# The gate's multiplication by u on GpSimd, and the setup's transfers in the weight queue

## What was changed

The gate takes two steps for each of four heads of a half: `sgu` = spatial matmul times weight plus bias, and `yab` = `sgu` times u. Before, VectorE does both, with one `sgu` buffer. After, VectorE does the first into one of three buffers, and GpSimd does the second in `gate_times`, which stands between the transfers in GpSimd's program. In the first pass the rows of half B, the pooling weights and the spatial bias rows move from SyncE's queue into GpSimd's, the order of the transfers there changes, and the statistics of half B come after all four pooling matmuls of A; ScalarE copies those four banks before it squares B's rows. At the end of the second layer the rows of the next tile are normed two at a step, so that none are left for after the loop.

```diff
--- before.py
+++ after.py
@@ -138,7 +138,7 @@
         rs = [sb("rs%d" % j, [128, SUB], F32) for j in range(2)]
         nf = [sb("nf%d" % j, [128, SUB], F32) for j in range(NNF)]
         rf = [sb("rf%d" % j, [128, SUB], F32) for j in range(NRF)]
-        sgu = sb("sgu", [128, SUB], F32)
+        sgu = [sb("sgu%d" % j, [128, SUB], F32) for j in range(3)]
         vg = [sb("vg%d" % j, [128, 512], F32) for j in range(4)]
         a_sub = sb("a_sub", [128, 4, 32 + SUB], F32)
         pa = sb("pa", [128, 16 + SUB], F32)
@@ -176,7 +176,7 @@
         ring_full = [sem("ring_full%d" % j) for j in range(RING)]
         side_full = [sem("side_full%d" % j) for j in range(2)]
         x_in = [[sem("x_in%d%d" % (j, k)) for k in range(KD // 2)] for j in range(3)]
-        x_s_in = sem("x_s_in")
+        x_s_in, x_first = sem("x_s_in"), [sem("x_first%d" % k) for k in range(KD // 2)]
         y_out = [[sem("y_out%d%d" % (j, k)) for k in range(KD)] for j in range(4)]
         small_in, state_in, bs_in = sem("small_in"), sem("state_in"), sem("bs_in")
         wsp_in, wpool_in = sem("wsp_in"), sem("wpool_in")
@@ -236,6 +236,12 @@
         def evicted(key):
 
             return bank_free[G[key] % NBANK], G[key] // NBANK + 1
+
+        def rows_in(sub, k):
+
+            if sub.q == 1:
+                return x_first[k // 2], 16
+            return x_in[sub.xj][k // 2], 16 * (sub.q // 3 + (sub.xj != 1))
 
         def col(c):
             return smallp[:, c:c + 1]
@@ -396,9 +402,11 @@
                         stats(i, B, 1)
                 bA = block_ready(8)
                 pool_in(i, A, bA, (0, 1))
-                if l == 0:
+                if late:
                     stats(i, B, 1)
                 pool_in(i, A, bA, (2, 3))
+                if i == 0:
+                    stats(i, B, 1)
                 bU = block_ready(8)
                 gate_u(i, A, bU)
                 if i == 0:
@@ -537,7 +545,7 @@
                     if sub.sample:
                         e.wait_ge(x_s_in, 16)
                     else:
-                        e.wait_ge(x_in[sub.xj][k // 2], 16 * (sub.q // 3 + 1))
+                        e.wait_ge(*rows_in(sub, k))
                 else:
                     e.wait_ge(*evicted(("f2", i - which, 1, sub.s, k)))
                 e.activation(out=sf[k % 4][:, :n], in_=xs[sub.xj][:, k, :n], func=AF.Square).then_inc(sq_done, 1)
@@ -661,16 +669,20 @@
                     gate_v(i, A, 2)
                     gate_v(i, A, 3)
                     if not late:
+                        for g in range(4):
+                            pool_in(i, A, g)
                         for k in range(KD):
                             square(i, B, 1, k)
                     table("abs_reciprocal_sqrt_and_small")
                     gate_root(i, A)
-                    pool_in(i, A, 0)
+                    if late:
+                        pool_in(i, A, 0)
                     root(i, B, 1)
                     for g in range(1, 4):
                         affine(i, B, 1, 2 * g - 2)
                         affine(i, B, 1, 2 * g - 1)
-                        pool_in(i, A, g)
+                        if late:
+                            pool_in(i, A, g)
                     affine(i, B, 1, 6)
                     affine(i, B, 1, 7)
                     gate_norm(i, A)
@@ -771,10 +783,8 @@
                         if ahead and fb == 2 and sub is A and fc == 8:
                             root(i + 1, nxt, 1)
                         if ahead and fb == 3 and sub is B:
-                            affine(i + 1, nxt, 1, fc - 12)
-                if ahead:
-                    for k in range(4, 8):
-                        affine(i + 1, nxt, 1, k)
+                            affine(i + 1, nxt, 1, 2 * (fc - 12))
+                            affine(i + 1, nxt, 1, 2 * (fc - 12) + 1)
                 if l == 0:
                     for k in range(KD):
                         square(i + 1, A, 1, k)
@@ -923,17 +933,13 @@
                 l, n, cn, nch = i % DEPTH, sub.n, sub.cn, sub.nch
                 b = G[("sp", i, sub.s, hh)] % NBANK
                 done = 4 * sub_no(i, sub.s) + hh
-                if done:
-                    e.wait_ge(yb_done, done)
+                if done > 2:
+                    e.wait_ge(yb_done, done - 2)
                 e.wait_ge(*full(("sp", i, sub.s, hh)))
-                e.scalar_tensor_tensor(out=sgu[:, :n].rearrange("p (c t) -> p c t", c=nch),
+                e.scalar_tensor_tensor(out=sgu[done % 3][:, :n].rearrange("p (c t) -> p c t", c=nch),
                                        in0=ps[b][:, :n].rearrange("p (c t) -> p c t", c=nch), scalar=col(C_GV + l * 4 + hh),
                                        in1=Bt[:, l * 4 + hh, 0:cn].unsqueeze(1).to_broadcast([128, nch, cn]),
                                        op0=ALU.mult, op1=ALU.add).then_inc(bank_free[b], 1)
-                e.wait_ge(*evicted(("sp", i, sub.s, hh)))
-                e.wait_ge(*evicted(("u", i, sub.s, hh)))
-                e.tensor_tensor(out=yab[:, 4 + hh, sub.c0:sub.c0 + n], in0=sgu[:, :n], in1=u_t[:, hh, sub.c0:sub.c0 + n],
-                                op=ALU.mult).then_inc(yb_done, 1)
 
             def residual(key, sub, m, gate):
 
@@ -1127,12 +1133,10 @@
                         if ahead and fb == 0:
                             sum_up(i + 1, nxt, 1, sub.s * 4 + fc)
                         if ahead and fb == 3 and sub is B:
-                            norm_rows(i + 1, nxt, 1, fc - 12)
+                            norm_rows(i + 1, nxt, 1, 2 * (fc - 12))
+                            norm_rows(i + 1, nxt, 1, 2 * (fc - 12) + 1)
                     if i == 0:
                         modulation(1, 4 + fb)
-                if ahead:
-                    for k in range(4, 8):
-                        norm_rows(i + 1, nxt, 1, k)
                 for sub, m in f2_order(subs, range(2)):
                     channel(i, 1, sub, m)
                 if i == 0:
@@ -1206,6 +1210,16 @@
                 else:
                     diff.then_inc(pair_done, 1)
 
+            def gate_times(i, sub):
+
+                n = sub.n
+                for hh in range(4):
+                    done = 4 * sub_no(i, sub.s) + hh
+                    e.wait_ge(*evicted(("sp", i, sub.s, hh)))
+                    e.wait_ge(*evicted(("u", i, sub.s, hh)))
+                    e.tensor_tensor(out=yab[:, 4 + hh, sub.c0:sub.c0 + n], in0=sgu[done % 3][:, :n], in1=u_t[:, hh, sub.c0:sub.c0 + n],
+                                    op=ALU.mult).then_inc(yb_done, 1)
+
             def load_ada(l, j):
                 if not on_side(l, j):
                     load_k(w_ada, l, j)
@@ -1231,19 +1245,26 @@
 
                 late = l == 0 and i > 0
                 second = Sub(i // DEPTH, 1)
-                if i == 0:
+                load_k(w_in, l, 0)
+                if i == 0:
+
+                    for k in range(KD // 2):
+                        e.dma_start(out=xs[1][:, 2 * k:2 * k + 2, :],
+                                    in_=x_p[:, 1, 2 * k * SUB:(2 * k + 2) * SUB].rearrange("p (k t) -> p k t", k=2)).then_inc(x_first[k], 16)
                     e.dma_start(out=WTraw, in_=wspT_d.rearrange("p (a t) -> p a t", t=128)).then_inc(wsp_in, 16)
                     e.dma_start(out=maskb[:, :], in_=maskt_d[:, :]).then_inc(wsp_in, 16)
-                load_k(w_in, l, 0)
                 if late:
                     e.wait_ge(fin_done, 8 * (fin_no(i - 1, 0) + 1))
                 load_k(w_in, l, 1)
                 if i == 0:
+                    e.dma_start(out=wpraw, in_=wpool_d.rearrange("p (l t) -> p l t", l=DEPTH)).then_inc(wpool_in, 16)
+                    for l1 in range(DEPTH):
+                        e.dma_start(out=bsr[l1], in_=bsrow_d[l1:l1 + 1, :].partition_broadcast(128)).then_inc(bs_in, 16)
                     load_ada(0, 4)
                     load_ada(0, 5)
                 if late:
-                    for k in range(KD // 2):
-                        e.wait_ge(x_in[second.xj][k], 16 * (second.q // 3 + 1))
+                    for k in range(0, KD, 2):
+                        e.wait_ge(*rows_in(second, k))
                 for j in range(2):
                     if i < DEPTH:
                         load_k(w_out, l, j)
@@ -1257,14 +1278,22 @@
                 if i == 0:
                     load_ada(0, 6)
                 if i == 0 or len(subs) > 2:
+                    gate_times(i, subs[0])
                     pool_pair(i, subs[1])
                 if i == 0:
-                    for j in range(7, 10):
-                        load_ada(0, j)
+                    load_ada(0, 7)
+                    gate_times(0, subs[1])
+                    load_ada(0, 8)
+                    load_ada(0, 9)
                 for fb in range(4):
                     load_k(w_ff1, l, fb)
-                    if fb == 0 and (i > 0 or len(subs) > 2):
+                    if fb == 0 and i > 0:
+                        if len(subs) == 2:
```

(11 more changed lines are left out.)

## What the kernel has to compute

```python
def spatial_gating(u, v, w_s, b_s):        # per chunk of 128 positions, 4 head groups
    mixed = einsum('hts,bnshc->bnthc', tril(w_s), v) + b_s
    return u * mixed

def trunk_layer(x, c, ...):
    sh1, sc1, g1, sh2, sc2, g2 = split(silu(c) @ w_ada + b_ada, 6)
    h = rms_norm(x, norm_mix_g) * (1 + sc1) + sh1
    z = h @ w_in
    a, u, v = z[:512], gelu(z[512:1024]), layer_norm(gelu(z[1024:]))
    ya = pool_mixer(a)                     # trailing means of 2/4/8/16, minus the token, per-group linear
    yb = spatial_gating(u, v, w_spatial, b_spatial)
    x = x + g1 * (concat(ya, yb) @ w_out)
    h2 = rms_norm(x, norm_ffn_g) * (1 + sc2) + sh2
    return x + g2 * (square(relu(h2 @ w_ff1)) @ w_ff2)

y = rms_norm(trunk_layer(trunk_layer(x)), final_norm_g)
```

## Baseline

| what | value |
|---|---|
| time, median of 3 (lowest to highest) | 4972.46 us (4906.55 to 5402.38) |
| the profiled execution's own time | 4910.05 us |
| its span, on the slowest core | 4908.3 us |
| TensorE busy | 4783.9 us (97%) |
| VectorE busy | 2557.7 us (52%) |
| ScalarE busy | 1854.1 us (38%) |
| GpSimd busy | 227.3 us (5%) |
| TensorE's waits for sums on VectorE (line 301) | 49.8 us in 13 times, longest 28.0 |
| TensorE's waits for `w_ada`, ring and side (line 289) | 25.1 and 7.7 us |
| TensorE's waits for gate products (line 355) | 6.4 us in 2 times |

### Its profile

How to read it: one execution, slowest core, us unless ns; L and a number is a source line. 1 busy time by engine, 2 the same in 40 slices (tenths; PEclk the granted TensorE clock), 3 DMA queues, 4 the chain that set the end, 5 groups by cost and what they waited for, 6 DMA issues and landing times.

```text
span 4908.3 us, 71479 instructions; the slowest of 8 cores (4882.7 to 4908.3 us)
## 1 busy us (share of the span) xinstructions
PE 4783.9 (97%) x24197; PEld 2209.2 (45%) x24197; DVE 2557.7 (52%) x4096; ACT 1854.1 (38%) x3078; POOL 227.3 (5%) x404
## 2 busy tenths in 40 slices
PE   4999999999999999999999999999999999999998
PEld 2444444444444444444444444444444444444444
DVE  3526456373554636446473544736456373563734
ACT  4315234162432524244252433525244262442522
POOL 0000000000000000000000000000000000000000
PEclk8999999999999999999999999999999999999999
DMA  7686444434444344534445344453434434344242
GB/s 149 124 148 133 90 103 86 103 70 85 112 81 105 73 78 108 107 69 87 69 104 120 78 77 95 88 112 76 74 100 86 103 73 84 88 88 87 66 77 63
DMA packets 84066, 456.44 MB, mean 93 GB/s; under 512 B 11264, under 2 KB 11520, under 8 KB 37120
## 3 DMA queue, kind: packets, MB, share of 16 engines
q0 software_dynamic: 52128, 377.81, 41.0%
q1 hardware_dynamic: 31584, 74.07, 4.3%
HBM read 761.79 MB, written 38.47 MB: 163 GB/s over the span
## 4 chain that ended last, share of the span: by engine, by line
PE 83%; DVE 6%; DMA 5%; issue 3%; ACT 3%; DVEq 0%; SPq 0%; POOL 0%; ACTq 0%; POOLq 0%
PE ps L367 36%; PE ps L377 34%; PE ps L355 6%; PE ps L315 2%; DMA xs<-x_p 2%; PE ps L307 2%; PE ps L325 2%; DMA ring<-w_ff 1%; DVE sgu L929 1%; DVE acc L830 1%; ACT h L574 1%; DMA ring<-w_in 1%; DVE st L899 1%; DVE Z L935 1%; DVE xs L945 1%
## 5 line engine op out<-in xcount | busy, mean ns | idle before, releaser
L377 PE MATMUL ps<-Z,ring 128*128 128x512 bf16 (+1 forms) x8704 | 1796.0, 368 | 4.9 <-DMA ring<-w_ff 4.9
L367 PE MATMUL ps<-h,ring 128*128 128x512 bf16 (+1 forms) x8704 | 1796.7, 368 | 2.3 <-DVE xs L945 0.8
L367 PEld LDWEIGHTS ps<-h,ring 128*128 128x128 bf16 x8704 | 817.9, 98 | 970.6 <-issue 6.3
L377 PEld LDWEIGHTS ps<-Z,ring 128*128 128x128 bf16 x8704 | 816.6, 98 | 972.2 <-issue 9.8
L632 ACT ACTIVATE rf<-ps 128x512 f32<-128x512 f32 x1088 | 615.8, 573 | 1651.0 <-PE ps L367 1604.0
L957 DVE TENSOR_TENSOR Z<-rf 128x512 bf16<-128x512 f32 x1088 | 713.2, 664 | 886.3 <-ACT rf L632 885.7
L945 DVE SCALAR_TENSOR_TENSOR xs<-ps,mod,xs 128x512 f32<-128x512 f32 (+1 forms) x816 | 580.7, 720 | 1086.7 <-PE ps L377 1080.3
L543 ACT ACTIVATE sf<-xs 128x512 f32<-128x512 f32 (+1 forms) x680 | 390.0, 603 | 938.7 <-DVE xs L945 656.8
L355 PE MATMUL ps<-Z,ring 128*128 128x512 bf16 (+1 forms) x2176 | 456.9, 371 | 10.9 <-DVE Z L935 6.4
L574 ACT ACTIVATE h<-nf,mod,gm 128x512 bf16<-128x512 f32 (+1 forms) x544 | 401.2, 785 | 111.5 <-DVE nf L839 109.8
L839 DVE TENSOR_TENSOR nf<-xs,rs 128x512 f32<-128x512 f32 (+1 forms) x544 | 339.5, 662 | 69.0 <-ACT rs L557 56.9
(11 more groups left out here) (64 smaller groups left out, 1314.4 us busy)
## 6 DMA issues: line engine op xcount, KB each, us to landing
ring<-w_ff POOLq DMA_DIRECT2D x256, 1024.0 KB, 8.4
ring<-w_in POOLq DMA_DIRECT2D x48, 1024.0 KB, 8.3
xs<-x_p SPq DMA_DIRECT2D x64, 512.0 KB, 10.9
y_fm<-xs SPq DMA_DIRECT2D x128, 256.0 KB, 2.4
ring<-wo_fold POOLq DMA_DIRECT2D x28, 1024.0 KB, 5.1
xs<-w_ada POOLq DMA_DIRECT2D x18, 1024.0 KB, 12.8
ring<-w_ada POOLq DMA_DIRECT2D x6, 1024.0 KB, 18.3
ring<-w_out POOLq DMA_DIRECT2D x4, 1024.0 KB, 28.2
```

Source lines behind the costliest of these rows:

```text
L367: ins = e.matmul(ps[b][:, :sub.n], blk[:, k, c:c + 128], h[:, k, sub.c0:sub.c0 + sub.n], start=k == 0, stop=k == KD - 1)
L377: ins = e.matmul(ps[b][:, :sub.n], blk[:, fc, c:c + 128], hid[:, fc, sub.c0:sub.c0 + sub.n], start=fc == 0, stop=fc == 15)
```

## Measured

Run time stayed within half a per cent, down by 0.49%.

| | before | after |
|---|---|---|
| time, median of 20 | 4907.53 us | 4886.05 us |
| fastest of 20 | 4904.97 us | 4873.94 us |
| ratio, with its 95% interval | | 0.9951 (0.9941 to 0.9962) |
| the profiled execution's own time; span of its slowest core | 4910.05; 4908.3 us | 4877.78; 4876.0 us |

So the change is worth 24 us of 4907 by the ratio, and 31 us by the fastest executions. Executions in which one half of the chip ran at a visibly lower clock are left out of the ratio; of the 14 that are left after the change, five lie 12 to 32 us above the fastest, while those of before lie closer together.

A forecast was written before the change was run, and what follows sets the result against it. TensorE was taken as the bound over most of the span, with gains only in the setup. From the profiled 4908 us, 24 won, 1 to 3 given back and 3 to 5 won made 4882 us, range 4860 to 4918.

The forecast's parts named there:

- the main term: Setup: moving half B's rows ahead in the weight queue shortens TensorE's wait for their statistics; 24 us won.
- Gate u starts near 69 us instead of 93, after a wait of about 6 us: Setup: rows land near 58.5 us, the statistics wait shrinks from 28 to about 6 us, gate u starts 24 us earlier.
- The `w_ada` block may give back 1 to 3 us: Setup, behind gate u: the ada weight block may take back 1 to 3 us of the gain.
- A shorter cold start may win: Together with less waiting on VectorE for banks and sums, a shorter cold start may win 3 to 5 us.
- Moving the product buys next to nothing: Long stretch, 700 to 4840 us: VectorE's multiplications by u are not on TensorE's path; nothing counted for moving them.
- The slower case: GpSimd's products hold up weight transfers, 4 us in each of 16 passes, with the setup's gain lost: 4972 us.

The follow-up runs named there:

- the setup part: Kernel before with moved transfers, bank copies before squares and statistics after all four pooling matmuls; gate and norm as before: ratio 0.9953, fastest 4885.44 us.
- the gate alone: Kernel before with the gate's product on GpSimd and three sgu buffers; setup as before: ratio 0.9975, fastest 4893.0 us.

## Review

### Why the prediction was right, and where its terms were off

Forecast were 4882 us (4860 to 4918) with 94% for a change of under 2%; measured were 4886 us, a ratio of 0.9951. The time came out within the range and on the side that was forecast. The sum took 26 us off the span of the profiled execution: 24 for the setup, 1 to 3 given back, 3 to 5 from shorter waits and a shorter cold start. The spans of the two profiled executions differ by 32.3 us. On their slowest cores 22.5 of these lie ahead of gate u of half A, 2.8 in the rest of the first pass, 0.1 in the passes between and 6.9 in the last tile. So the main term was right; the last tile was not in the sum, and its 6.9 us are about what separates 26 from 32.

**The main cause is the place of one transfer.** Before, the rows of the second half, 2 MB, went behind SyncE's wait for the first `w_in` block, were issued from 45.35 us on and shared full DMA engines with weights that are needed later; their last quarter could be squared at 84.44 us, and TensorE stood still for 28.04 us. ScalarE's squares of the first three quarters in the kernel before:

```profile
59.31 1.15 ACT L543 ACTIVATE sf<-xs 128x512 f32<-128x512 f32 x2 [3.24 <-DMA xs<-x_p]
67.88 1.15 ACT L543 ACTIVATE sf<-xs 128x512 f32<-128x512 f32 x2 [7.43 <-DMA xs<-x_p]
75.38 1.15 ACT L543 ACTIVATE sf<-xs 128x512 f32<-128x512 f32 x2 [6.34 <-DMA xs<-x_p]
```

After, GpSimd issues them from 18.31 us on, ahead of the third `w_in` block, and the last quarter landed at 58.7 us, before ScalarE came to it. With the transfers moved and every order of work left as before, the kernel took 0.9951 of the time before (0.9936 to 0.9966); with the new order of copies and statistics on top of that, 0.9953. With the rows on SyncE's queue and only that order changed, it took 4904.33 us against 4904.97 at best, and the statistics came at 85.5 us instead of 86.9. So the place of the transfers is shown to be the cause, and the order is shown not to be; that of all the moved transfers it is the rows' that counts is read from the trace, where the 28.04 us end some 2.5 us after the last of them could be squared. The Trainium skill, "DMA: Bandwidth & Descriptors", section "Issuing engines are not separate DMA queues", says that transfers from different issuing engines run on the same DMA engines and interleave. The trace of before agrees: with a DMA share of 1.01 from 60 to 88 us, the quarters of the rows landed at 59.2, 67.8, 75.3 and 84.4 us, and in turn with them weight blocks of GpSimd's queue at 62.3, 70.7, 78.7 and 85.3 us.

**"Gate u starts near 69 us instead of 93, after a wait of about 6 us": right, and for the reason given.** It started at 70.59 us instead of 93.14 on the slowest cores, after a wait of 7.51 us. The steps were forecast well: the second `w_in` block landed at 51.6 us (52 forecast), the rows at 58.7 (58.5), the third block at 66.5 (67), and TensorE reached the statistics at 62.70 (62.4). What came late was the end of the chain. ScalarE squared from 63.28, because it first had to copy the fourth pool bank at 62.79, and VectorE's sums ended at 70.06 us, 2.4 us after the last square, where the forecast had left them about 1.5.

**"The `w_ada` block may give back 1 to 3 us": it did not.** The matmuls that use this block ran at 79.99 us, directly behind gate u and without a wait.

**"A shorter cold start may win": it did not.** On the slowest core before, after 28 us of idling, 16 matmuls took 6.05 us, against 3.62 for such a group at the full clock; after the change, after 7.5 us of idling, 32 took 9.56, against 7.07. Either way some 2.5 us are lost: the granted clock was 0.50 behind the shorter wait too (from 70.6 to 75 us; before, from 87.25 to 90), which is the lower of its two levels, 1.2 of 2.4 GHz.

**"Moving the product buys next to nothing": the mis-sized step.** The prediction took it from the long steady stretch, where it is true: TensorE's work there is 4112.58 us in 4140 and the change leaves it so. But the two ends are not like that stretch, and the page of before already listed two waits for gate products, 6.4 us in all. With only the product moved, and three `sgu` buffers for it, the kernel took 0.9975 of the time before (0.9962 to 0.9987), about 12 us less; the prediction had counted nothing for the product, and 3 to 5 us for shorter waits and a shorter cold start together, without a row for them. Of the 12 us some 8 are found in two places. In the first pass, VectorE frees a bank of the spatial matmuls only between products, and the fold matmuls waited for that (0.45 and 1.41 us on the slowest core before; 0.28 after); with gate and norm steps changed and the setup left alone the first pass was 3.2 us shorter and the last tile 5.2. In the last tile, the output projection of the 64 sample tokens waits for its gate, once in each layer. Before, then after, in TensorE's timeline (each on one core, first layer):

```profile
4306.55 3.47 PE L355 MATMUL ps<-Z,ring 128*128 128x64 bf16 x64 [3.18 <-DVE Z L935]
```

```profile
4278.94 1.79 PE L361 MATMUL ps<-Z,ring 128*128 128x64 bf16 x56 [1.71 <-POOL Z L1220]
4281.50 0.39 PE L361 MATMUL ps<-Z,ring 128*128 128x64 bf16 x8 [0.77 <-DVE xs L951]
```

A wait of 3.18 us became one of 1.71 and, further on, one of 0.77 for VectorE's residual. From the start of the wait to the last of the 64 matmuls it is 6.65 us before and 4.67 after, about 2 us in each layer. Before, these 64 took 54 ns each, after the change 56 of them took 32 ns each; the granted clock was 0.58 over the former and 1.00 over the latter. But the clock is not what these 2 us hang on: with the setup changed and the gate left as before, one core kept a granted clock of 1.00 there, and the same stretch took as long, 6.66 us, 1.12 of them waits for VectorE's residuals. On two of the six cores compared, not the same two in both layers, the time between the statistics on either side was nearly another 2 us longer before (30.4 to 30.8 us instead of 28.7); on one of them, in the first layer, the matmuls that follow ran at a granted clock of 0.84. After the change that time was 26.7 or 26.8 us on every core. The last tile, two passes, became 5.8 us shorter in all.

**Weight transfers were not held up.** The slower case, 4 us per pass for products that stand before weight loads, did not occur. From the first pass's end to the last tile the two kernels took 4047.8 and 4048.9 us, and TensorE's waits for `w_ff` blocks were 4.9 and 6.4 us.

**What stays open.** By the fastest executions the parts add up: 19.5 us for the setup part, 12.0 for the gate alone, 31.0 for both. By the ratios they do not (0.9953 times 0.9975 is 0.9928, measured 0.9951); the ratio of the changed kernel takes in five executions that lie well above its fastest. Why they do was not tried. No run has the three `sgu` buffers without the product's move, so the two are not told apart, and some 4 of the 12 us of that step are not located.

### What to carry to other kernels

When TensorE is 97% busy, look for the gain in the first and last stages, and ask for each wait there which transfer ends it: a transfer that is needed early belongs ahead of the weights that are needed later, in the same queue, not behind a semaphore in another one. Do not price a move between engines from the steady stretch alone; look up the waits for its result in the stages that have little matmul work to hide them. A wait can cost more than its length: behind the 28.04 us wait the granted clock was 0.50, and 16 matmuls took 6.05 us instead of 3.62. But look at several cores before you put a loss down to the clock.

### What the runs showed of the hardware

GpSimd's products slow VectorE, and only in some instructions. VectorE lost 90.3 us of products (88.5 of 512 columns, 1.8 of 64), but its busy time fell only from 2557.7 to 2510.9 us. Instruction groups of VectorE by form, before and then after (count, busy us, mean ns):

```profile
L880 DVE TENSOR_TENSOR_SCAN pb<-a_sub 128x528 f32<-128x528 f32 x64 | 80.3, 1255 | 4.1 <-DVE Z L892 0.5 <-DVE Z L884 0.5
L884 DVE SCALAR_TENSOR_TENSOR Z<-pb,a_sub 128x512 bf16<-128x512 f32 x64 | 44.3, 693 | 7.6 <-DVE pb L880 0.9
L929 DVE SCALAR_TENSOR_TENSOR sgu<-ps,smallp_sb,Bt 128x512 f32<-128x512 f32 x128 | 96.0, 750 | 16.5 <-DVE Z L935 14.1 <-PE ps L334 0.8
```

```profile
L890 DVE TENSOR_TENSOR_SCAN pb<-a_sub 128x528 f32<-128x528 f32 x64 | 91.7, 1433 | 3.4
L894 DVE SCALAR_TENSOR_TENSOR Z<-pb,a_sub 128x512 bf16<-128x512 f32 x64 | 54.1, 845 | 7.3 <-DVE pb L890 0.5
L939 DVE SCALAR_TENSOR_TENSOR sgu<-ps,smallp_sb,Bt 128x512 f32<-128x512 f32 x128 | 89.9, 743 | 15.5 <-PE ps L340 9.4 <-POOL Z L1220 6.1
```

The scan and the pooling difference, which read two operands from SBUF and run in part beside the products, went from 1255 to 1433 and from 693 to 845 ns. The gate's first step, which reads one of its two tensors from PSUM, took 750 before and 743 after. In the setup of the changed kernel one scan beside a product took 2.09 us and one after it 1.26. The Trainium skill, "SBUF — State Buffer", section "Who interferes with whom", says that a VectorE instruction with two SBUF inputs contends with a GpSimd instruction that reads SBUF. The trace agrees, in both directions: GpSimd's subtraction, unchanged, rose from 999 to 1177 ns. No cost of it is seen in the passes between the first and the last tile: 4047.8 us before and 4048.9 after.
